# A decoder layer on one core: the turned rows of x kept in DRAM, and the FFN's residual added late

## The chip, the cores and the metric

The kernel runs on one core of one Trainium2 chip. A core has four engines that compute (TensorE for matmuls, VectorE, ScalarE and GpSimd, called PE, DVE, ACT and POOL in the profile) and SyncE (SP), which here issues nearly all DMAs. TensorE's results go to PSUM, and the others work on SBUF and PSUM. Times are microseconds on the device for one execution; the metric is the median of the runs.

## The reference, cut to what matters

One layer for 512 prompt rows and 8 sample rows of 2048 columns, in 32-bit floats:

```
z = rms_norm(x, g_mix)                       # x / sqrt(mean(x^2) + eps) * g
q, k, v, qi, ki, wi, u, ga, gb = split(z @ w_in)
attn = attention over the keys that an indexer (qi, ki, wi) picks
pool = trailing means of u over 2, 4, 8, 16 rows, less u, mapped per group
merged = sigmoid(ga + b_a) * (attn @ w_attn_out) + sigmoid(gb + b_b) * (pool @ w_pool_out)
h = x + merged @ w_out
y = h + relu(rms_norm(h, g_ffn) @ w_up)^2 @ w_down
return rms_norm(y, g_final), and q/k/v-side outputs
```

Two places of it matter here: x itself comes back in `h = x + ...`, long after z was made of it, and h comes back in `y = h + ...`.

## The kernel before, in words

Everything is held turned: a tile has 128 of the 2048 columns on the partitions and all 520 rows along its free side, as two halves of 260 (256 prompt rows and 4 sample rows). There are 16 such tiles of x (`m`, 0 to 15). To keep 32-bit accuracy on fast matmuls, each weight and each moving tile is split into a high and a low half (ScalarE writes the high one, VectorE or GpSimd subtracts it for the low one), and a product is three matmuls with N=260 for each half of the rows: high by high, low by high, high by low.

**Opening.** SyncE loads the sample rows (`xs`) and four tiles of 128 prompt rows (`xt`). For each of these six row blocks ScalarE sums the squares (line 841, its product going into a PSUM bank), VectorE works out one over the root and multiplies the rows by it (1400). TensorE then turns a 128-column tile with six transposes (`x_turn`, 1982) into a PSUM bank; ScalarE reads it, times the gain, as the high half `zh` (857), VectorE makes the low half `zl` (1406), and TensorE uses both in the first unit of weights. A unit is a block of 128 output columns, 16 tiles deep (`unit`, 1921), with hooks: other work put behind the matmuls of a given tile. In the opening the hooks are the transposes of the tile three further on.

**Queries, keys and values** go through one list of events with due times (`qkv_timeline`), in which "vnat" is the turning back of v, four transposes, which VectorE copies to `vn` and the attention's next matmul (2152) uses.

**Output projection** (`merged @ w_out`, 16 units). VectorE adds a unit's PSUM bank to the tile of x and so makes h in `z2` (`add_product`, 1705). x has been overwritten with z long before, so x is loaded again: ScalarE issues strided loads of 128 columns (`residual_in`, 1046), TensorE turns them in a hook after matmul 12 of each unit (`residual`, 2247), and ScalarE copies the result to `z2` (1060). h is also stored to `residual_scratch` in DRAM. The squares of h are summed for the second norm: two matmuls with a matrix of ones (`square_sums`, 2267) give the sum for each row on all 128 partitions, and VectorE turns this 128x520 block into one over the mean square (`inverse_variance`, 1786).

**FFN.** It runs in 64 sets of 7 products each (`PRODUCT`), a seven-product scheme for 2x2 blocks: 32 sets of the up half, whose result goes to `ffn_scratch` in DRAM, and 32 of the down half: eight groups of four sets, where set `c` of a group adds to output tiles 4c to 4c+3 of `h`. Products alternate between PSUM banks, and in the down half VectorE reads each product out of its bank and adds it to `h` (1813). In the first four down sets the four first reads of an output tile are added not to `h` but to the residual, loaded by SyncE in four blocks of 128x4x520 (`residual_load`, 712). SyncE's queue is a hand-written order: per set the weights, a store of FFN results or operands of the next group (`operand_load`, 706), each behind the wait that frees its place.

## Time and profile before

| | |
|---|---|
| median of 3 runs | 2784.74 us (2783.96 to 2785.22) |
| the profiled execution | 2783.02 us, its span 2781.3 us, 52020 instructions |
| mean granted TensorE clock | 0.993 |
| PE busy (matmuls) | 2704.3 us, 97% of the span |
| PEld (weight loads) | 2633.8 us, 95% |
| DVE | 1870.9 us, 67% |
| ACT | 1087.5 us, 39% |
| POOL | 540.2 us, 19% |
| DMA | 438.96 MB, mean 158 GB/s |

Busy time is the union of an engine's instructions. A share is an average over stages with different limits; a stretch is read by its own rows. The granted clock is the share of full speed (2.4 GHz) that TensorE was given.

### The profile page before, as it was taken

The page shows a single profiled execution, that of the slowest core. Times are in us where ns is not written, and L with a number is a line of the kernel's source. Part 1 is how long each engine was busy: PE and PEld are TensorE (multiplying, and loading weights), DVE is VectorE, ACT ScalarE, POOL GpSimd, SP SyncE. Part 2 cuts the span into 40 slices and gives each one's busy share as a digit, 9 for nine tenths or more (in the row PEclk, how much of TensorE's full clock was granted, in tenths as well). Part 3 has the DMA queues.
Part 4 walks back from the last instruction along what each step waited for, and adds up shares of the span by engine and source line. Part 5 has one row for each costly group of instructions (what it writes and reads, how often), then busy time and mean ns, then how long its engine had stood idle before and what let it go on. Part 6 is the DMA issues. An engine that isn't in the chain of part 4 may idle for free.

```text
span 2781.3 us, 52020 instructions
## 1 busy us (share of the span) xinstructions
PE 2704.3 (97%) x21946; PEld 2633.8 (95%) x21946; DVE 1870.9 (67%) x2482; ACT 1087.5 (39%) x1344; POOL 540.2 (19%) x216
## 2 busy tenths in 40 slices
PE   6999999999999999999999999999997999999998
PEld 5998999999999879999989999999997999999998
DVE  4666864664646304332159999999996888888887
ACT  5133223233232213323345556555553333333344
POOL 2433432333337433343310000000000000000000
PEclk9999999999999999999999999999999999999999
DMA  6233332332328444433325555565667565554542
GB/s 197 77 114 97 109 101 82 97 103 80 103 98 288 163 144 138 138 125 121 121 84 176 198 194 208 185 217 180 220 218 293 191 223 190 197 196 176 210 168 92
DMA packets 285658, 438.96 MB, mean 158 GB/s; under 512 B 10346, under 2 KB 200002, under 8 KB 280169
## 3 DMA queue, kind: packets, MB, share of 16 engines
q1 hardware_dynamic: 248979, 380.17, 40.2%
q10 hardware_dynamic: 29262, 30.28, 3.3%
q0 software_dynamic: 7200, 25.30, 2.6%
q8 instruction: 174, 2.85, 0.4%
q14 instruction: 43, 0.35, 0.0%
HBM read 352.11 MB, written 83.79 MB: 157 GB/s over the span
## 4 chain that ended last, share of the span: by engine, by line
PE 86%; issue 5%; DVE 3%; DMA 2%; POOL 2%; ACT 1%; SPq 0%; DVEq 0%; ACTq 0%; POOLq 0%
PE PP L1939 33%; PE PP L2321 22%; PE PP L2328 16%; PE AB L2328 6%; PE PP L1966 3%; POOL lo L1219 2%; PE AB L1951 1%; PE AB L2152 1%; DMA ffn_scratch<-fs 1%; PE AB L2206 1%; DMA qb<-q_scratch 1%; DVE prod L1638 1%; PE AB L2027 1%; PE AB L2143 0%; DVE lo L1739 0%
## 5 line engine op out<-in xcount | busy, mean ns | idle before, releaser
L1088 ACT ACTIVATE hi<-raw 128x1024 fp32r<-128x1024 f32 x448 | 475.2, 1062 | 660.1 <-PE PP L2321 220.9
L1219 POOL TENSOR_TENSOR lo<-raw,hi 128x2048 fp32r<-128x2048 f32 x104 | 479.6, 4612 | 785.9 <-ACT hi L820 785.9
L1739 DVE TENSOR_TENSOR lo<-raw,hi 128x1024 fp32r<-128x1024 f32 x448 | 545.4, 1218 | 34.9 <-PE PP L2321 27.0
L2328 PE MATMUL PP<-rg,hi 128*128 128x260 f32 x2560 | 465.8, 283 | 12.7 <-DVE h L1813 12.7
L1939 PE MATMUL PP<-zh,hi 128*128 128x260 f32 x2080 | 432.6, 289 | 2.0 <-DVE dheld L1429 1.1
L1939 PE MATMUL PP<-zh,lo 128*128 128x260 f32 x2080 | 419.8, 283 | 0.0
L1939 PE MATMUL PP<-zl,hi 128*128 128x260 f32 x2080 | 419.4, 283 | 0.0
L2328 PEld LDWEIGHTS PP<-rg,hi 128*128 128x128 f32 x2560 | 396.2, 189 | 13.6 <-issue 13.3
L2328 PE MATMUL PP<-rg,lo 128*128 128x260 f32 x1280 | 362.5, 283 | 0.0
L1939 PEld LDWEIGHTS PP<-zh,hi 128*128 128x128 f32 x2080 | 321.9, 189 | 9.6 <-issue 7.4
L1939 PEld LDWEIGHTS PP<-zh,lo 128*128 128x128 f32 x2080 | 321.6, 189 | 0.0
L1939 PEld LDWEIGHTS PP<-zl,hi 128*128 128x128 f32 x2080 | 321.3, 189 | 0.0
L820 ACT ACTIVATE hi<-raw 128x2048 fp32r<-128x2048 f32 x104 | 198.7, 1911 | 150.8 <-PE PP L1939 132.6
L2328 PEld LDWEIGHTS PP<-rg,lo 128*128 128x128 f32 x1280 | 241.6, 189 | 0.0
L2328 PE MATMUL AB<-rg,hi 128*128 128x260 f32 x1024 | 188.0, 283 | 3.0 <-DVE lo L1739 3.0
L2328 PEld LDWEIGHTS AB<-rg,hi 128*128 128x128 f32 x1024 | 158.6, 189 | 3.2 <-DVE lo L1739 3.2
L1813 DVE TENSOR_TENSOR h<-PP,h 128x520 f32<-128x520 f32 x148 | 103.2, 698 | 78.4 <-PE PP L2328 78.0
L2328 PE MATMUL AB<-rg,lo 128*128 128x260 f32 x512 | 145.2, 284 | 0.0
L831 ACT COPY held<-eps 1x1 f32<-1x1 f32 x49 | 9.1, 186 | 274.0 <-PE PP L1939 257.8
L1939 PE MATMUL PP<-mgh,hi 128*128 128x260 f32 x512 | 104.6, 285 | 0.0
L1939 PE MATMUL PP<-mgh,lo 128*128 128x260 f32 x512 | 103.1, 283 | 0.0
L1939 PE MATMUL PP<-mgl,hi 128*128 128x260 f32 x512 | 103.1, 283 | 0.0
(428 smaller groups left out, 5784.4 us busy)
## 6 DMA issues: line engine op xcount, KB each, us to landing
raw<-in_w_in_dram SPq DMA_DIRECT2D x36, 2048.0 KB, 8.1
raw<-in_w_up_dram SPq DMA_DIRECT2D x32, 2048.0 KB, 10.7
raw<-in_w_down_dram SPq DMA_DIRECT2D x32, 2048.0 KB, 8.2
ffn_scratch<-fs SPq DMA_DIRECT2D x32, 1820.0 KB, 7.4
rg<-ffn_scratch SPq DMA_DIRECT2D x56, 1040.0 KB, 10.4
raw<-in_w_out_dram SPq DMA_DIRECT2D x8, 2048.0 KB, 9.8
gates_scratch<-gst ACTq DMA_DIRECT2D x32, 260.0 KB, 3.2
...
```

The costliest lines, as they stand in the source:

```text
L820: act.activation(part(hi, kind, u), raw_unit(kind, u), ACT.Copy).then_inc(hi_done, 1)
L1088: act.activation(ring_hi(i), product_weights(s, pos), ACT.Copy).then_inc(up_hi, 1)
L1219: pool.tensor_tensor(part(lo, kind, u), raw_unit(kind, u), part(hi, kind, u).bitcast(F32), ALU.subtract)\
L1638: dve.tensor_tensor(prod[:, :], kv[:, g % 4, :], qb[:, b % 2, :], ALU.mult).then_inc(s_kvu, 1)
L1739: dve.tensor_tensor(ring_lo(i), product_weights(s, pos), ring_hi(i).bitcast(F32), ALU.subtract)\
L1813: ins = dve.tensor_tensor(acc, bank, onto, ALU.add)
L1939: mm = pe.matmul(PP[:, slot, f, 0:HC], w[:, k, P * e:P * e + P], a[:, f, :], start=(k == 0 and n == 0), stop=(k == nk - 1 and n == 2))
L1951: mm = pe.matmul(out, sta(stas[a], rows), mov(movs[b], rows), start=(n == 0), stop=(n == 2))
L1966: mm = pe.matmul(PP[:, u % 2, 0, 0:QI_N], w[:, k, :], a, start=(k == 0 and n == 0), stop=(k == KD - 1 and n == 2))
L2027: mm = pe.matmul(AB[:, 2 * e + f, 0:HC], wpg[:, g, k, P * e:P * e + P], poolT[:, 2 * g + k, f, :], start=(k == 0), stop=(k == 1))
L2321: mm = pe.matmul(out, w[:, k, :], a, start=(k == 0 and n == 0 and opens), stop=(k == KH - 1 and n == 2), skip_group_check=True)
L2328: mm = pe.matmul(out[:, e, :], w[:, k, P * e:P * e + P], slot[:, k, r, :], start=(k == 0 and n == 0 and opens), stop=(k == 3 and n == 2), ...
```

## The change

It does four things.

- *Opening.* Two tiles of prompt rows are loaded ahead of the sample rows, which now lie in one block of 36 partitions and take one pass, so there are five row blocks. ScalarE's squares go to a place in SBUF, and each block's mean square is kept (`norm_var`). After each turned tile ScalarE makes a second, plain copy (`xc`, three buffers), which SyncE stores to DRAM (`x_turned_scratch`). This copy is of x divided by its root mean square, so the root mean squares are kept too: VectorE puts them on diagonals (`rmsd`), six matmuls with ones spread them over the partitions (`norms_spread`), VectorE copies the block and SyncE stores it. The first unit uses the low halves of its weights four tiles later, and ScalarE's weight split in this loop moves from tile 5 to tile 7. While it waits for the rows of x, TensorE has no work, as before.
- *Output projection.* The reloading, turning and copying of x is gone. One load brings all turned tiles to `z2`, another the root mean squares, and VectorE multiplies tile by tile (`residual_in`) ahead of the addition.
- *Second norm.* The squares are summed into one column per row block, VectorE takes the reciprocal of single columns, ScalarE puts them on diagonals and six matmuls spread them; ScalarE copies the block to `rvar`. VectorE's part comes after product slot 6, before it was slot 8.
- *FFN.* In the first four down sets the first reads are plain copies by ScalarE, and nothing is added to them. The residual comes in 16 loads of 128x520 from the third down set on, one a set, and VectorE adds one a set in down sets 5 to 20, counted from 0 (`add_residual`). The final gain is loaded in set 56, before in 58. Besides, "vnat" is due one step earlier.

```
+OPENING_SETS = UP_SETS + 4
 ACT_READS = {e: n + 1 for n, e in enumerate(
-    e for e in PRODUCT if e[0] < UP_SETS and e[1] in (FIRST, SEVENTH, SIXTH, THIRD))}
+    e for e in PRODUCT if e[0] < OPENING_SETS and e[1] in (FIRST, SEVENTH, SIXTH, THIRD))}
 DVE_READS = {e: n + 1 for n, e in enumerate(
-    e for e in PRODUCT if e[0] >= UP_SETS or e[1] in (SECOND, FIFTH, FOURTH))}
+    e for e in PRODUCT if e[0] >= OPENING_SETS or e[1] in (SECOND, FIFTH, FOURTH))}
...
-    res = [at(f"res{n}", [P, 4, 2, HC], F32, o) for n, o in enumerate(DOWN_SLOT[7:10] + [ZS])]
+    res = [at(f"res{n}", [P, 2, HC], F32, o) for n, o in enumerate(
+        [ZS + 2080 * n for n in range(7)] + [61440] + [SM + 1312 + 2080 * n for n in range(6)] + [ZS, ZS + 2080])]
...
-    xs = at("xs", [4, 2, D], F32, R2 + 32768)
+    xs = at("xs", [36, D], F32, R2 + 32768)
+    squares = at("squares", [P, D], F32, R1 + 33280)
+    xc = [at(f"xc{n}", [P, 2, HC], F32, SM + o) for n, o in enumerate((1312, 3392, 5984))]
+    rmsb = at("rmsb", [P, 2, HC], F32, R2C + 17152)
+    rmsd = at("rmsd", [P, 4, P], F32, R2C + 28224)
+    rmsd_s = at("rmsd_s", [36, 36], F32, R2C + 26240)
...
-            ev.append((16 * (5 + jj) + 3.2, "vnat", jj))
+            ev.append((16 * (5 + jj) + 2.2, "vnat", jj))
...
-    X_ROWS = [(xs[:, f, :], 4 + f, 4, 4 if f == 0 else None) for f in range(2)] + \
-        [(xt[:, t, :], t, P, t) for t in range(4)]
+    X_ROWS = [(xt[:, t, :], t, P) for t in range(2)] + [(xs[:, :], 4, 36)] + [(xt[:, t, :], t, P) for t in (2, 3)]
...
-        sp.dma_start(xs[:, :, :], xsm).then_inc(s_x[4], 16)
-        sp.dma_start(xt[:, 0, :], xpr[:, 0, :]).then_inc(s_x[0], 16)
+        for t in range(2):
+            sp.dma_start(xt[:, t, :], xpr[:, t, :]).then_inc(s_x[t], 16)
+        sp.wait_ge(s_eps, 2)
+        for f in range(2):
+            sp.dma_start(xs[32 * f:32 * f + 4, :], xsm[:, f, :]).then_inc(s_x[4], 16)
...
-        sp.wait_ge(s_xT, KD)
+        for m in range(KD):
+            sp.wait_ge(s_xc, m + 1)
+            sp.dma_start(x_dram[m], xc[m % 3][:, :, :].rearrange("p f c -> p (f c)")).then_inc(s_xo[m % 3], 16)
+        sp.wait_ge(s_rsp, 2)
+        sp.dma_start(r_dram, rmsb[:, :, :].rearrange("p f c -> p (f c)")).then_inc(s_xr, 16)
...
-                load(n, par, wide_dst(par), wo[:, :, bass.ds(it * 512 + 256 * k, 256)])
+        for m in range(D_PAIRS):
+            n = N_D + m
+            slot_free(n)
+            load(n, n % 2, wide_dst(n % 2), wo[:, :, 256 * m:256 * m + 256])
+            if m == 1:
+                for k in range(3):
+                    sp.wait_ge(s_xo[k], 16 * len(range(k, KD, 3)))
+                sp.wait_ge(s_xr, 16)
+                sp.wait_ge(pe_halves, 4 * N_D - 2)
+                sp.dma_start(z2[:, :, :, :].rearrange("p m f c -> p m (f c)"),
+                             x_dram[:].rearrange("m p c -> p m c")).then_inc(s_xr, 16)
+                sp.wait_ge(s_ml, KD)
+                sp.dma_start(rmsc[:, :, :].rearrange("p f c -> p (f c)"), r_dram).then_inc(s_xr, 16)
...
-        def residual_load(c):
-            sp.dma_start(res[c][:, :, :, :].rearrange("p m f c -> p m (f c)"),
-                         h_dram[4 * c:4 * c + 4].rearrange("m p c -> p m c")).then_inc(s_res[min(c, 1)], 16)
+        def residual_load(n):
+            if n >= 2:
+                sp.wait_ge(s_res[n % 2], 16 * (n // 2))
+            if n >= 14:
+                wait_read(sp, OPENING_SETS + n - 12, FIRST)
+            sp.dma_start(res[n][:, :, :].rearrange("p f c -> p (f c)"), h_dram[residual_tile(n)])\
+                .then_inc(s_res[n % 2], 16)
...
-                residual_load(3)
+            if 0 <= s - (OPENING_SETS - 2) < KD:
+                residual_load(s - (OPENING_SETS - 2))
...
-            if s == SETS - 6:
+            if s == SETS - 8:
...
-            act.activation(AB[0:rows_, :, :], row, ACT.Square, accum_out=ss[0:rows_, q:q + 1]).then_inc(s_ss, 1)
+            act.activation(squares[0:rows_, :], row, ACT.Square, accum_out=ss[0:rows_, q:q + 1]).then_inc(s_ss, 1)
...
+            if m >= 3:
+                act.wait_ge(s_xo[m % 3], 16 * (m // 3))
             act.activation(zh[:, m, :, :], x_banks(m), ACT.Copy, scale=vecT[:, m:m + 1]).then_inc(s_zh, 1)
-            if m == 5:
+            act.activation(xc[m % 3][:, :, :], x_banks(m), ACT.Copy).then_inc(s_xc, 1)
+            if m == 7:
                 split_high(2)
...
-            act.wait_ge(s_xrt, m + 1)
-            act.activation(z2[:, m, :, :], AB[:, 0:2, 0:HC], ACT.Copy).then_inc(s_xrd, 1)
-            if m < KD - 2:
-                residual_in(m + 2, m % 2)
...
                 return
-            if pos == THIRD:
+            if s >= UP_SETS:
+                act.activation(out_tiles(h, down_set(s)[1], pos), product_bank(s, pos), ACT.Copy).then_inc(s_ra, 1)
+            elif pos == THIRD:
...
+        def spread_inverse():
+            act.wait_ge(s_hss, 2)
+            for t in range(4):
+                act.activation(rspread[:, P * t:P * t + P], ident[:, :], ACT.Copy, scale=rstd[:, t:t + 1])
+            for f in range(2):
+                c = SEQ + 4 * f
+                ins = act.activation(rspread[0:4, c:c + 4], ident[0:4, 0:4], ACT.Copy, scale=rstd[0:4, 4 + f:5 + f])
+            ins.then_inc(s_hss, 1)
+
+        def inverse_in():
+            act.wait_ge(s_hss, 4)
+            act.activation(rvar[:, :, :], AB[:, 2:4, 0:HC], ACT.Copy).then_inc(s_hss, 1)
...
+            if m == 9:
+                for (_, q, rows_) in X_ROWS:
+                    s = slice(0, rows_)
+                    then(dve.tensor_tensor(rms[s, q:q + 1], norm_var[s, q:q + 1], rstd[s, q:q + 1], ALU.mult))
+                    dve.tensor_scalar(rmsd_s[:, :] if q == 4 else rmsd[:, q, :], ident[s, s], rms[s, q:q + 1], None,
+                                      ALU.mult).then_inc(s_xn, 1)
+        dve.wait_ge(s_rsp, 1)
+        dve.tensor_copy(rmsb[:, :, :], AB[:, 2:4, 0:HC]).then_inc(s_rsp, 1)
...
+        def residual_in(m):
+            then(dve.tensor_tensor(z2[:, m, :, :], z2[:, m, :, :], rmsc[:, :, :], ALU.mult))
+
+        dve.wait_ge(s_xr, 48)
+        residual_in(0)
         for m in range(KD - 1):
             add_product(m)
+            residual_in(m + 1)
             add_squares(m)
             if m:
                 ffn_input(m - 1)
...
-            then(dve.tensor_scalar(rvar[:, :, :], AB[:, 2:4, 0:HC], 1.0 / D, EPS, ALU.mult, ALU.add))
-            then(dve.reciprocal(rvar[:, :, :], rvar[:, :, :]))
+            order.mark(dve.tensor_scalar(var[:, 0:4], AB[:, 3, 0:4], 1.0 / D, EPS, ALU.mult, ALU.add))
+            then(dve.tensor_scalar(var[0:4, 4:6], AB[0:4, 3, 4:6], 1.0 / D, EPS, ALU.mult, ALU.add))
+            order.mark(dve.reciprocal(rstd[:, 0:4], var[:, 0:4]))
+            dve.reciprocal(rstd[0:4, 4:6], var[0:4, 4:6]).then_inc(s_hss, 1)
...
-                elif g == 0:
-                    dve.wait_ge(s_res[min(c, 1)], 48 if c else 16)
...
-                onto = out_tiles(res[c], 0, pos) if g == 0 and before_it is None else acc
-                ins = dve.tensor_tensor(acc, bank, onto, ALU.add)
+                ins = dve.tensor_tensor(acc, bank, acc, ALU.add)
             ins.then_inc(s_rd, 1)
 
+        def add_residual(n):
+            s = OPENING_SETS + n
+            wait_read(dve, s, THIRD)
+            dve.wait_ge(s_res[n % 2], 16 * (n // 2 + 1))
+            acc = h[:, residual_tile(n), :, :]
+            then(dve.tensor_tensor(acc, acc, res[n][:, :, :], ALU.add))
...
+            if pos == FIRST and 0 < s - OPENING_SETS <= KD:
+                add_residual(s - OPENING_SETS - 1)
...
+        def norms_spread():
+            pe.wait_ge(s_xn, 2 * NORMS)
+            for f in range(2):
+                pe.matmul(AB[:, 2 + f, HP:HC], ones[0:36, :], rmsd_s[:, 32 * f:32 * f + 4], start=True, stop=True)
+                for t in range(2):
+                    mm = pe.matmul(AB[:, 2 + f, P * t:P * t + P], ones[:, :], rmsd[:, 2 * f + t, :], start=True,
+                                   stop=True)
+            mm.then_inc(s_rsp, 1)
...
-        unit(1, "wide", z, [0, 0], ready=lambda k: pe.wait_ge(s_zl, k + 1), counts=4,
-             hooks={m - 3: (lambda m=m: x_turn(m)) for m in range(3, KD)})
+        def first_unit():
+            h_w, l_w = part(hi, "wide", 1), part(lo, "wide", 1)
+            late = 4
+            pe.wait_ge(hi_done, 2)
+            for k in range(KD + late):
+                if k < KD:
+                    pe.wait_ge(s_zl, k + 1)
+                    for n, a in enumerate(z(k)):
+                        for f in range(2):
+                            pe.matmul(PP[:, 1, f, 0:HC], h_w[:, k, :], a[:, f, :], start=(k == 0 and n == 0), stop=False)
+                if k == late:
+                    pe.wait_ge(lo_done, 2)
+                if k >= late:
+                    for f in range(2):
+                        mm = pe.matmul(PP[:, 1, f, 0:HC], l_w[:, k - late, :], zh[:, k - late, f, :], start=False,
+                                       stop=(k == KD + late - 1))
+                if k + 3 < KD:
+                    x_turn(k + 3)
+                elif k == KD:
+                    norms_spread()
+            mm.then_inc(pe_halves, 4)
+
+        first_unit()
 
         def state_windows():
...
-        def residual(it, k):
-            def go():
-                pe.wait_ge(s_xr[k % 2], it * 64 + 32 * (k // 2 + 1))
-                pe.wait_ge(s_xrd, it * 4 + (k + 1))
-                for t in range(4):
-                    pe.transpose(AB[:, t // 2, P * (t % 2):P * (t % 2) + P], xres[:, k % 2, t, :], ident[:, :])
-                for f in range(2):
-                    mm = pe.transpose(AB[:, f, HP:HC], xress[:, k % 2, f, :], ident[0:4, 0:4])
-                mm.then_inc(s_xrt, 1)
-            return go
-
...
             for f in range(2):
-                mm = pe.matmul(AB[:, 3 - f, 0:HC], ones[:, :], ssum[:, f, :], start=True, stop=True)
+                mm = pe.matmul(AB[0:4, 3, 4 + f:5 + f], ssum[:, f, HP:HC], ones[:, 0:1], start=True, stop=True)
+            mm.then_inc(s_hss, 1)
+
+        def inverse_spread():
+            pe.wait_ge(s_hss, 3)
+            for t in range(4):
+                pe.matmul(AB[:, 3 - t // 2, P * (t % 2):P * (t % 2) + P], ones[:, :], rspread[:, P * t:P * t + P],
+                          start=True, stop=True)
+            for f in range(2):
+                c = SEQ + 4 * f
+                mm = pe.matmul(AB[:, 3 - f, HP:HC], ones[0:4, :], rspread[0:4, c:c + 4], start=True, stop=True)
             mm.then_inc(s_hss, 1)
 
         UP_MOVING = {
@@ -2286,8 +2385,6 @@
                     pe.wait_ge(drained[0], DR_E)
```

Where instructions stand before and after, at three places. SyncE at the passage from the up half to the down half (`raw` are weights, `fs` FFN results to DRAM, `rg` operands of the first down group, `res` the residual). Before:

```order
L708 DMA rg5_83<-ffn_scratch 128x4x520
L713 DMA res0_88<-residual_scratch 128x4x520
L708 DMA rg6_84<-ffn_scratch 128x4x520
L628 DMA raw_49<-in_w_down_dram 128x8x512
L713 DMA res1_89<-residual_scratch 128x4x520
L713 DMA res2_90<-residual_scratch 128x4x520
L703 DMA ffn_scratch<-fs_73 128x3640
L628 DMA raw_49<-in_w_down_dram 128x8x512
L703 DMA ffn_scratch<-fs_73 128x3640
L713 DMA res3_91<-residual_scratch 128x4x520
```

SyncE at the same place, after:

```order
L735 DMA rg5_83<-ffn_scratch 128x4x520
L735 DMA rg6_84<-ffn_scratch 128x4x520
L644 DMA raw_49<-in_w_down_dram 128x8x512
L730 DMA ffn_scratch<-fs_73 128x3640
L644 DMA raw_49<-in_w_down_dram 128x8x512
L730 DMA ffn_scratch<-fs_73 128x3640
L735 DMA rg7_85<-ffn_scratch 128x4x520
L644 DMA raw_49<-in_w_down_dram 128x8x512
L735 DMA rg8_86<-ffn_scratch 128x4x520
L644 DMA raw_49<-in_w_down_dram 128x8x512
L744 DMA res0_88<-residual_scratch 128x520
```

The four blocks of residual are out of this stretch, and the first small one stands behind two more sets of weights. VectorE at the end of the opening's loop (`zl` are the low halves of z, `pmI`, `pmF` and `gidF` small tables for the sample's pages). Before:

```order
L1406 SCALAR_TENSOR_TENSOR zl_53<-AB,vecT_147,zh_52 128x520 x2
L1406 SCALAR_TENSOR_TENSOR zl_53<-PP,vecT_147,zh_52 128x520
L1413 TENSOR_SCALAR pmI_185<-pmI_185 128x1
L1414 CAST pmF_186<-pmI_185 128x1
L1415 CAST gidF_183<-tabG_182 128x8
```

VectorE there, after:

```order
L1453 TENSOR_TENSOR rms_216<-norm_var_219,rstd_215 128x1
L1454 TENSOR_SCALAR rmsd_114<-ident_164,rms_216 128x128
L1447 SCALAR_TENSOR_TENSOR zl_53<-AB,vecT_166,zh_52 128x520 x2
L1447 SCALAR_TENSOR_TENSOR zl_53<-PP,vecT_166,zh_52 128x520
L1447 SCALAR_TENSOR_TENSOR zl_53<-AB,vecT_166,zh_52 128x520 x2
L1447 SCALAR_TENSOR_TENSOR zl_53<-PP,vecT_166,zh_52 128x520
L1457 COPY rmsb_113<-AB 128x520
L1462 TENSOR_SCALAR pmI_204<-pmI_204 128x1
L1463 CAST pmF_205<-pmI_204 128x1
```

The last of the ten small operations for the norms stand in the loop, and the copy of the spread norms stands between the loop and the small tables. TensorE in the stage of queries, keys and values, around the turning back of v (`vT`; the unit's matmuls have `zh` and `zl`, those with `pT` and `pr` belong to the attention). Before:

```order
L1939 MATMUL PP<-zh_52,hi_50 128x260 x2
L1939 MATMUL PP<-zl_53,hi_50 128x260 x2
L1939 MATMUL PP<-zh_52,lo_51 128x260 x2
L2122 MATMUL AB<-ident_145,vT_133 128x128 x4
L2152 MATMUL AB<-pT_138,vn_134 64x128 x2
```

TensorE there, after:

```order
L2219 MATMUL AB<-ident_164,vT_152 128x128 x4
L2004 MATMUL PP<-zh_52,hi_50 128x260 x2
L2004 MATMUL PP<-zl_53,hi_50 128x260 x2
L2004 MATMUL PP<-zh_52,lo_51 128x260 x2
L2249 MATMUL AB<-pT_157,vn_153 64x128 x2
```

The four transposes now stand six matmuls ahead of the product that uses their copy, and stood right before it.

## Rows read from the trace of the kernel before

**Rows 1.** Windows: stretch, length, busy (instructions) per engine, PEclk, DMA share, GB/s

```profile
1400.00:1500.00 100.00, 89.15 (x696) 86.55 (x695) 72.28 (x71) 48.28 (x55) 6.40 (x2) 0.97 0.30 94
2100.00:2200.00 100.00, 87.23 (x693) 86.50 (x694) 77.23 (x81) 32.06 (x30) 0.00 (x0) 0.93 0.68 249
2200.00:2300.00 100.00, 100.00 (x837) 100.00 (x837) 85.61 (x90) 37.21 (x35) 0.00 (x0) 1.00 0.53 191
```

**Rows 2.** Timeline, VectorE, output projection: start, us, engine line operation [idle before, releaser]

```profile
1405.70 0.70 DVE L1709 TENSOR_TENSOR z<-PP,z 128x520 f32<-128x520 f32 x1 [9.34 <-PE PP L1939]
...
1418.08 0.70 DVE L1709 TENSOR_TENSOR z<-PP,z 128x520 f32<-128x520 f32 x1 [9.34 <-PE PP L1939]
```

**Rows 3.** Timeline of SyncE's queue: weight loads of sets at and behind the passage

```profile
2064.20 0.37 SPq L628 DMA_DIRECT2D raw<-in_w_down_dram  x1
...
2144.96 0.37 SPq L628 DMA_DIRECT2D raw<-in_w_down_dram  x1
...
2165.09 0.37 SPq L628 DMA_DIRECT2D raw<-in_w_down_dram  x1
...
2185.22 0.37 SPq L628 DMA_DIRECT2D raw<-in_w_down_dram  x1
```

**Rows 4.** Timelines of TensorE, ScalarE and VectorE at the passage

```profile
2091.17 0.40 PE L2328 MATMUL PP<-rg,hi 128*128 128x260 f32 x2
...
2117.07 1.72 ACT L1136 ACTIVATE fs<-qf 128x1820 fp32r<-128x1820 f32 x1 [8.68 <-DMA ffn_scratch<-fs]
...
2121.05 0.51 PE L2328 MATMUL AB<-rg,hi 128*128 128x260 f32 x2 [2.99 <-DVE lo L1739]
...
2134.08 0.70 DVE L1813 TENSOR_TENSOR h<-PP,res 128x520 f32<-128x520 f32 x1 [8.24 <-DMA res<-residual_scratch]
```

**Rows 5.** Windows, 5 us in the passage, columns as in the first group

```profile
2095.00:2100.00 5.00, 2.08 (x18) 1.87 (x16) 0.80 (x2) 1.41 (x2) 0.00 (x0) 1.00 1.05 394
```

**Rows 6.** Waits of TensorE, whole run: waiter, releaser, us in total, times, longest

```profile
PE PP L2328 <- DVE h L1813: 12.7, 3, 9.6
...
PE AB L2152 <- DVE vn L1580: 3.1, 4, 0.8
...
PE AB L2340 <- DMA gvec<-in_norm_final_g_dram: 2.4, 1, 2.4
```

**Rows 7.** Timelines of ScalarE, TensorE and VectorE in the opening

```profile
4.71 1.87 ACT L841 ACTIVATE AB<-xs 4x2048 f32<-4x2048 f32 x1 [2.60 <-DMA xs<-in_x_sample_dram]
...
14.88 1.86 ACT L841 ACTIVATE AB<-xt 128x2048 f32<-128x2048 f32 x1
...
17.10 1.86 ACT L841 ACTIVATE AB<-xt 128x2048 f32<-128x2048 f32 x1
...
21.62 1.11 PE L1988 MATMUL PP<-ident,xt 128*128 128x128 f32 x4 [13.09 <-DVE xt L1400]
...
26.63 0.80 PE L1939 MATMUL PP<-zh,hi 128*128 128x260 f32 x2 [0.90 <-POOL lo L1247]
...
33.60 1.91 ACT L820 ACTIVATE hi<-raw 128x2048 fp32r<-128x2048 f32 x1
...
49.41 0.76 DVE L1406 SCALAR_TENSOR_TENSOR zl<-PP,vecT,zh 128x520 fp32r<-128x520 f32 x1 [0.81 <-ACT zh L857]
...
52.30 0.48 PE L1939 MATMUL PP<-zh,hi 128*128 128x260 f32 x2 [1.11 <-DVE dheld L1429]
```

**Rows 8.** Tile views, issue to landing: xt; gates_scratch (380 to 800 us); residual_scratch

```profile
DMA to landing us min/median/max: 6.0/7.4/10.6
...
DMA to landing us min/median/max: 2.0/2.1/2.1
...
DMA to landing us min/median/max: 2.0/5.6/16.8
```

**Rows 9.** Timeline of VectorE at the start of the up half

```profile
1469.70 3.40 DVE L1789 RECIPROCAL rvar<-rvar 128x520 f32<-128x520 f32 x1
...
1477.29 1.22 DVE L1751 TENSOR_TENSOR raw<-raw 128x1024 f32<-128x1024 f32 x1 [1.46 <-DMA raw<-in_w_up_dram]
```

90 lines of the change are left out of this document (47 added, 43 removed).

## The prediction

> **What bounds the kernel now.** I read the busy time in stretches of 100 us first. Where nothing disturbs it, TensorE is busy for 100.00 of 100, with VectorE 14 us free and ScalarE 63 [rows 1], so a change pays only if it takes matmuls away or closes a hole in TensorE's time. The same rows show two of the holes: the first stretch of the FFN's up half (about 11 us idle), the passage from the up half to the down half (12.8 us idle, and a granted clock of 0.93) [rows 1]. Then I read the timelines of the places that the diff touches, in the order of the sizes of their terms: the output projection [rows 2], the passage [rows 3 to 5], two single waits of TensorE that the list of waits names [rows 6], the opening [rows 7, 8] and the start of the up half [rows 9]. The sum below goes against the profiled execution, 2783.0 us with its surroundings (span 2781.3); the median of the runs shown is 1.7 us above it.
>
> **Output projection: 14.0 us less.** Before, each of the 16 units holds six transposes of a residual tile. VectorE adds the products of two following units 12.38 us apart, each time after 9.34 us of waiting for TensorE [rows 2], so a unit takes 12.38. Without the six it is 96 matmuls. A down set is 168 matmuls of the same width in 20.13 us (2165.09 to 2185.22, [rows 3]), 0.1198 each, so 96 take 11.50. That is 0.88 a unit, 14.1 for 16, and I take 14.0. What replaces them: one 4.2 MB load of the turned x from DRAM, one load of the norms, and one product of 128x520 a unit on VectorE (0.70 by the addition of the same shape, [rows 2]), which lies in the 9.34 of waiting. The big load starts when the last unit but one of the merge is through, since its place is free only then. At the 394 GB/s that a full queue gave [rows 5] it takes 11 us; the first product of the stage comes 11.5 us after the stage begins, and TensorE needs the bank back only after two units (23 us). Nothing waits for it. If that cover failed, the price would be the time by which the load overruns those 23 us.
>
> **Passage to the down half: 19.7 us less.** SyncE issues one weight load a set, each when the last weights of a set have been split, so these issues are a clock of the sets. From 2064.20 to 2144.96 are three sets, 80.76 us; three steady sets are 60.39 [rows 3]. The passage loses 20.4. The cause is in the rows of that place: VectorE stood 8.24 us until the residual had landed, and TensorE waited 12.7 us in all for VectorE's additions [rows 4, 6]; ScalarE stood 8.68 us until an earlier FFN store had landed (2117.07), which held TensorE 2.99 us until 2121.05 [rows 4]. Both wait for transfers behind a full queue. The rest, 20.4 - 12.7 - 3.0 = 4.7, I put down to the clock that fell after these holes (0.93 over that stretch, [rows 1]). The change takes four residual loads of 1 MB out of that queue. The first reads of each output tile no longer add anything, and for four of the seven products ScalarE copies them to h (about 0.70 each, with 63 us of 100 free, [rows 1]). The residual comes in 16 loads of 260 KB, from the third down set on, one a set, and is added three sets (60 us) after each load is issued. That addition, 0.70 a set for 16 sets, lies in VectorE's free time: 14.4% of 20.13 is 2.9 us a set [rows 1].
> What is late next is the same FFN store. Three of the residual loads stood ahead of it, 3.2 MB, at 394 GB/s 8.1 us [rows 5]; so ScalarE gets it at about 2109 instead of 2117. Before, TensorE started 4.0 us after that landing (2121.05 less 2117.07). Without the earlier stalls the product in question is the ninth of the down half, due 8 x 2.87 us after the first one (2091.17, [rows 4]), at 2114.1; 2109 + 4.0 is 2113. The margin is 1 us, so I leave 0.7 of the 20.4 for it. The bounds: 20.4 if nothing is left, 13 if the store comes 3 us later than I reckon and the clock falls once more (about 4 of the 4.7).
>
> **Two single waits: 5.5 us less.** The final gain is issued two sets (40 us) earlier; before, TensorE waited 2.4 us for it [rows 6], and I take 2.5 with the restart. And in the stage of queries, keys and values the four transposes of v stand one step, six matmuls (0.72), earlier. In each of the stage's four passes TensorE waited 0.8 us for VectorE's copy behind them, 3.1 in all [rows 6]. The copy now ends about when it is wanted, so 0.72 of each goes: 2.9 to 3.1, I take 3.0. The transposes themselves need v's copy out of its bank, and are not held by it as long as that copy ends a step sooner than they began; no row of a wait stands there, so the end of the bound is 0 to 3.1.
>
> **Opening: 3.5 us more.** Row by row of x ScalarE takes 2.22 us (14.88 to 17.10, [rows 7]), and there are now five passes, not six: 2.2 less. But the first to come was the small sample block, at 4.71; now it is a whole tile of x. Tiles landed 6.0 us and more after their issue [rows 8]; issued at 0.8 and with nothing ahead, I take 6.5: 1.8 more. The wait for POOL's low halves (0.90) goes, since they are used four steps later: 0.9 less, and the four delayed thirds (0.24 each) let the transposes run 1.0 ahead. Against that: each tile now has a second ScalarE copy (0.70) between its transposes and VectorE's step, so the last VectorE step comes 0.7 later. A step of TensorE is six matmuls (0.72) and six transposes (0.88), 1.6 us, and a tile is needed two steps after its transposes: 3.2 less 1.5 for ScalarE and VectorE and 0.2 of hops left a slack of 1.5, and 0.8 is left now. Then ScalarE's weight split in the loop (1.91, [rows 7]) costs TensorE about 1.0, and the ten small VectorE operations in the middle (about 2.2) about 1.2. At the end VectorE now waits for six more matmuls (0.88, the same six shapes as in the output projection), copies the norms (0.70) and only then does the small work that ends in the memset for which TensorE already waits 1.11 us: from the end of the last VectorE step (49.41 + 0.76) to the next unit (52.30) it was 2.1 [rows 7], it will be 5.0: 2.9 more. Together -2.2 + 1.8 - 0.9 - 1.0 + 0.7 + 1.0 + 1.2 + 2.9 = 3.5. Bounds: -1 (the tile lands at 5, the small stalls are absorbed) and +7 (it lands at 7, and one fall of the clock costs 2 to 3).
> The squares of x are now written to SBUF, no longer to PSUM. ScalarE's pass over 128x2048 took 1.86 into PSUM and 1.91 from SBUF to SBUF [rows 7], so five passes cost 0.25 at most, which is inside the rounding. The Trainium skill speaks against this edit ("ScalarE: Activation LUTs", Step-by-step: what each stage is for: a destination in PSUM is quicker to reach for ScalarE than one in SBUF); it gives no figure, and by the two rows the term would be 3.75, not 3.5.
>
> **Start of the up half: nothing.** The residual copy that held ScalarE before the first weights goes (about 0.6 less). The 3.40 us reciprocal [rows 9] becomes four tiny operations, but two other hops come in its place (six diagonal products on ScalarE, six matmuls of 0.88 on TensorE). The reciprocal was not what ended last: a few us behind it VectorE stood 1.46 us for the second set's weights [rows 9]. Their load is issued when the eleventh low half is done, which the new small operations now delay by some 0.7. So -0.6 and +0.7. Bounds: -4 (the idle 11 us of the stretch, [rows 1], shrink by the reciprocal, the clock stays up) to +3.
>
> **Sum.** 2783.0 - 14.0 - 19.7 - 5.5 + 3.5 = 2747.3; with 1.7 for the median, 2749.0.
>
> **Rivals.**
> *The queue stays full at the passage.* Seven operand loads (1.06 MB each), three weight loads (2.1) and two FFN stores (1.9) are 17 MB of their own there. If they, and not the residual, are what the store waits behind, it lands at 2117 as before; TensorE waits 2117 + 4.0 - 2114.1 = 7 us and the clock falls once (about 4): 2749.0 + 11 - 0.7 = 2759. For it: the DMA share is 1.05 at the place [rows 5]. Against it: the longest stall, 8.24, waited for the residual by name. Chance 0.15.
> *The stores of x bind the opening (slower).* Each of three staging buffers is refilled only when its store has landed, and ScalarE waits for that ahead of z. Three steps are 4.8 us; 1.4 of ScalarE and 0.2 of hops leave 3.2 for a store. Beyond that, each of some 4.3 rounds is lengthened by the excess. Stores of this size landed in 2.0 to 2.1 in a quiet stretch, but some in 16.8 behind other traffic [rows 8]. At 16.8 it would cost 4.3 x 13.6 = 58, and 2807; it takes all of the gain from 11.6 on. Against it: the queue is nearly empty in that part of the opening. Chance 0.03.
> *The up half gains.* If the reciprocal did hold TensorE, another 4 us go: 2745. Chance 0.18.
> *TensorE stays at half clock longer in the opening.* It starts as cold as before, having nothing to do while the rows of x come (13.09 us idle, [rows 7]), and has new holes of 1 to 3 us. If the clock came up only at the end of the 30 us, 30 us at half speed instead of some 8 (two matmuls took 0.80 at 26.63 and 0.48 at 52.30, [rows 7]) would cost about 11: 2760. Chance 0.05.
> The forecast itself has 0.59.
>
> **How the numbers follow.** What a measurement of this kernel can tell from no change is about 0.2%, 5.6 us. The forecast's own bounds, with the terms not all at their ends at once, are 2742 to 2756. With the first rival above it (2759, and its own spread) the range is 2741 to 2761. Only the store rival ends slower, so faster has 0.95; slower 0.03; a mixture of leftovers that cancels the gain to within 5.6 us, 0.02.
>
> **What would show it.** Steps in the output projection 11.5 us apart, with no transposes in them. Weight loads 20.1 us apart through the whole passage, no wait of VectorE for the residual, and the granted clock at 1.00 there; a stall of a few us on the ninth product if the store is late. No wait for the gain or for the copy of v. The second weight unit starting some 3 to 4 us later than the 52.30 of [rows 7]. The prediction is wrong if the passage still shows a hole of more than 3 us, or if ScalarE waits for stores in the opening.

## The result

The changed kernel takes 2769.28 us (median of 7 runs, 2760.47 to 2772.52), the kernel before 2784.74 (7 runs, 2782.07 to 2785.35). The ratio is 0.9942, with a 95% interval of 0.993 to 0.9955. It is faster, as forecast, but by 15.5 us and not by 36: 2749.0 was forecast, with a range of 2741 to 2761, and the time lies above it. The profiled execution of the changed kernel took 2769.97, its span is 2768.2 (before: 2781.3).

Both traces can be compared at landmarks, work that both kernels do. The time of a landmark in the changed kernel less its time before is the sum of all that was lost or gained up to there, so the difference between two following rows is one term of the prediction.

| landmark (what stands there) | before | after | after less before | the stretch ending here | forecast |
|---|---|---|---|---|---|
| end of the opening (TensorE turns `kiS`) | 60.03 | 79.94 | +19.9 | opening +19.9 | +3.5 |
| sample attention (TensorE turns `Sall`) | 920.63 | 940.09 | +19.5 | queries, keys, values -0.45 | -3.0 |
| first matmul of the output projection | 1232.21 | 1252.47 | +20.3 | sample attention and merge +0.8 | 0 |
| first matmul of the up half | 1430.91 | 1437.00 | +6.1 | output projection -14.2 | -14.0 |
| first weight load of the down half | 2064.20 | 2071.64 | +7.4 | up half +1.35 | 0 |
| fourth weight load of the down half | 2144.96 | 2134.03 | -10.9 | passage -18.4 | -19.7 |
| first turning back of y | 2721.01 | 2707.65 | -13.4 | down half, with the gain -2.4 | -2.5 |

All but two of the terms came out within 1.4 us. The opening cost 16.4 us more than I had reckoned, and that is most of the 22.3 us by which the forecast column misses; the turning of v is another 2.5, and the other five together are 3.4.

### The opening after

TensorE's timeline of the opening: from the first transposes of x on, the instructions with a wait of more than 1 us ahead of them, and the landmark (start, us, engine line operation, in brackets the idle time before it and what ended it).

```profile
21.00 1.12 PE L2053 MATMUL PP<-ident,xt 128*128 128x128 f32 x4 [9.11 <-DVE xt L1440]
...
37.34 0.80 PE L2080 MATMUL PP<-zh,hi 128*128 128x260 f32 x2 [5.94 <-DVE zl L1447]
...
52.20 0.80 PE L2080 MATMUL PP<-zh,hi 128*128 128x260 f32 x2 [2.12 <-DVE zl L1447]
...
67.66 0.48 PE L2004 MATMUL PP<-zh,hi 128*128 128x260 f32 x2 [2.14 <-DVE dheld L1478]
...
79.94 0.22 PE L2110 MATMUL AB<-ident,kiS 64*8 64x64 f32 x1
```

The rows of x come as reckoned: the first transposes start at 21.00, before at 21.62 [rows 7]. Then there are three holes (TensorE idle), 5.94, 2.12 and 2.14 us, where the loop before had none over 1.2 [rows 7]. Behind each of them TensorE ran at a granted clock of 0.50, half speed, for a while (windows of 4 us; columns as in [rows 1]):

```profile
24.00:28.00 4.00, 4.00 (x20) 3.30 (x19) 2.02 (x3) 1.98 (x4) 1.88 (x2) 1.00 0.05 0
36.00:40.00 4.00, 2.66 (x12) 2.31 (x13) 2.28 (x3) 2.92 (x6) 0.00 (x0) 0.50 0.49 187
52.00:56.00 4.00, 3.80 (x17) 3.45 (x18) 1.48 (x3) 1.04 (x2) 0.00 (x0) 0.50 0.17 67
72.00:76.00 4.00, 4.00 (x20) 4.00 (x21) 0.23 (x1) 0.00 (x0) 3.93 (x1) 0.50 0.88 248
```

The same windows before have a granted clock of 1.00 throughout. (In the first window the clock reads 1.00 although a pair of matmuls still took 0.64: the cold start, which the kernel before has too, shows only in the durations.) From the durations of the matmuls (0.64 for a pair at half clock, 0.40 at full) the slow stretches run from 37.3 to 41, 52.2 to 58.5 and 68.7 to 78.7, some 20 us, of which about half is lost. So the 19.9 are, as an estimate, about 9 us of holes (11.2 with two of 0.5, less the 0.90 and 1.11 of the kernel before [rows 7]) and 10 us of clock.

What the first hole waits for stands in the timelines of SyncE's queue and of ScalarE:

```profile
17.99 3.75 SPq L657 DMA_DIRECT2D tabG<-in_page_table_dram  x8
21.79 0.44 SPq L659 DMA_DIRECT2D st<-in_state_pool_dram  x1
23.64 37.45 SPq L662 DMA_DIRECT2D x_turned_scratch<-xc  x16
...
35.23 0.69 ACT L885 ACTIVATE zh<-PP,vecT 128x520 fp32r<-128x520 f32 x1 [9.20 <-DMA x_turned_scratch<-xc]
```

ScalarE waited 9.20 us until the first store of x, issued at 23.64, had landed. The view of that tile, opening only:

```profile
DMA to landing us min/median/max: 2.0/2.0/11.5
```

And the view of `tabG`, the page table spread over the partitions:

```profile
DMA to landing us min/median/max: 6.1/8.2/11.9
```

The typical store of x lands in 2.0 us, the first in 11.5. Ahead of it on SyncE's queue stand the eight loads of `tabG`, 16x8 elements of 4 bytes each, 0.5 KB a load, and between them and the store the load of the pooling state `st`, 480 KB. The eight took 6.1 to 11.9 us to land, the state's load 12.6. From 24 to 28 us the DMA share was 0.05 and 0 GB/s were moved (the first window above): the queue was as good as empty in bytes, and not free.

### The other places after

The output projection, VectorE: the steps are 11.53 apart (1414.14 to 1425.67), where [rows 2] had 12.38; no transposes stand in it any more. Sixteen such steps are 13.6 us; the rest of the 14.2 is a wait of 0.57 us ahead of the first matmul of the up half, which is gone.

```profile
1414.14 0.70 DVE L1757 TENSOR_TENSOR z<-PP,z 128x520 f32<-128x520 f32 x1 [8.43 <-PE PP L2004]
...
1425.67 0.70 DVE L1757 TENSOR_TENSOR z<-PP,z 128x520 f32<-128x520 f32 x1 [8.43 <-PE PP L2004]
```

The passage, timelines of SyncE, ScalarE and TensorE:

```profile
2071.64 0.37 SPq L644 DMA_DIRECT2D raw<-in_w_down_dram  x1
...
2116.17 1.73 ACT L1158 ACTIVATE fs<-qf 128x1820 fp32r<-128x1820 f32 x1 [3.36 <-DMA ffn_scratch<-fs]
...
2126.12 0.48 PE L2425 MATMUL PP<-rg,hi 128*128 128x260 f32 x2 [1.47 <-ACT h L1132]
...
2134.03 0.37 SPq L644 DMA_DIRECT2D raw<-in_w_down_dram  x1
```

The windows of 100 us there, columns as in [rows 1]:

```profile
2100.00:2200.00 100.00, 98.53 (x822) 98.35 (x821) 79.93 (x78) 47.20 (x54) 0.00 (x0) 1.00 0.70 256
2200.00:2300.00 100.00, 100.00 (x837) 100.00 (x836) 88.80 (x96) 36.88 (x35) 0.00 (x0) 1.00 0.57 202
```

The three sets of [rows 3] take 62.39 us now (80.76 before, 60.39 when steady). TensorE is busy for 98.53 of 100 at clock 1.00, before 87.23 at 0.93 [rows 1]. ScalarE still waits for the FFN store, at 2116.17; that is 2108.7 on the clock of the trace before (7.44 us earlier), and I had reckoned about 2109.

The turning of v, TensorE:

```profile
462.94 0.63 PE L2219 MATMUL AB<-ident,vT 128*128 128x128 f32 x4 [0.41 <-DVE vS L1616]
```

And the line of it in the list of TensorE's waits, columns as in [rows 6]:

```profile
PE AB L2219 <- DVE vS L1616: 1.6, 4, 0.4
```

No wait for `vn` is left (3.1 us in [rows 6]); four waits ahead of the transposes are new.

### The profile page after: what moved, and what is told of

It is laid out like the page before. It is cut to its first block, busy times and chain, and to the rows that moved or that the text cites. A ratio compares the mean times of both kernels' runs of the same rounds, so it can differ in the third digit from the quotient of the medians.

```text
span 2768.2 us, 51928 instructions
## 1 busy us (share of the span) xinstructions
PE 2702.0 (98%) x21882; PEld 2634.1 (95%) x21882; DVE 1885.5 (68%) x2506; ACT 1093.1 (39%) x1363; POOL 540.6 (20%) x216
## 4 chain that ended last, share of the span: by engine, by line
PE 86%; issue 5%; DVE 3%; POOL 2%; DMA 2%; ACT 1%; DVEq 0%; SPq 0%; ACTq 0%; POOLq 0%
PE PP L2004 32%; PE PP L2418 23%; PE PP L2425 16%; PE AB L2425 6%; PE PP L2031 3%; POOL lo L1258 2%; PE AB L2016 1%; PE AB L2249 1%; PE AB L2303 1%; DMA qb<-q_scratch 1%; DVE prod L1687 1%; PE AB L2124 1%; PE AB L2233 0%; DMA x_turned_scratch<-xc 0%; PE AB L2240 0%
## 5 line engine op out<-in xcount | busy, mean ns | idle before, releaser
L2004 PE MATMUL PP<-zh,hi 128*128 128x260 f32 x2048 | 425.9, 289 | 2.1 <-DVE dheld L1478 2.1
L1866 DVE TENSOR_TENSOR h<-PP,h 128x520 f32<-128x520 f32 x148 | 103.2, 698 | 68.7 <-PE PP L2425 68.3
```

What stands on the lines that cost most here:

```text
L1866: ins = dve.tensor_tensor(acc, bank, acc, ALU.add)
L2004: mm = pe.matmul(PP[:, slot, f, 0:HC], w[:, k, P * e:P * e + P], a[:, f, :], start=(k == 0 and n == 0), stop=(k == nk - 1 and n == 2))
```

## The experiments

Each kernel is the changed one with the edit named. The end of the opening is the landmark of the table above, in that kernel's one profiled execution, which in e3 and e4 was the shortest of the four runs (2757.88 and 2757.31). The kernel before, run beside them, had medians of 2784.07 to 2784.47. "Less" below is the median against the 2769.28 of the changed kernel; the intervals of e3 and e4 overlap with its interval.

| | edit | median us | runs | ratio to before (95%) | end of the opening |
|---|---|---|---|---|---|
| | the changed kernel | 2769.28 | 7 | 0.9942 (0.993 to 0.9955) | 79.94 |
| e1 | small loads on GpSimd's queue | 2761.39 | 4 | 0.9913 (0.9896 to 0.9929) | 74.16 |
| e2 | six staging buffers | 2755.20 | 4 | 0.9896 (0.9879 to 0.9912) | 69.08 |
| e3 | ten small operations early | 2762.74 | 4 | 0.9928 (0.9911 to 0.9944) | 69.59 |
| e4 | TensorE busy while it waits | 2765.36 | 4 | 0.9938 (0.9922 to 0.9955) | 73.25 |
| e5 | eight small loads gone | 2753.12 | 4 | 0.9887 (0.9872 to 0.9902) | 67.15 |
| e6 | memset first | 2757.73 | 4 | 0.9907 (0.9892 to 0.9922) | 69.58 |
| e7 | one turning of v back | 2765.83 | 1 | none | 79.36 |
| e8 | e3 to e7 together | 2742.52 | 5 | 0.9851 (0.9838 to 0.9865) | 58.66 |
| e9 | e8 without e4 | 2747.99 | 4 | 0.9864 (0.9848 to 0.9879) | 59.49 |
| e10 | e8 and six buffers | 2741.46 | 5 | 0.9846 (0.9833 to 0.986) | 57.46 |

### Why the first stores land late: e1, e2, e5

e1, on SyncE (GpSimd issues the same loads ahead of its first subtraction):

```
-        sp.dma_start(tabI[:, :], page_table).then_inc(s_tab, 16)
...
-            for g in range(NPG):
-                sp.dma_start(tabG[16 * g:16 * g + 16, :],
...
-        sp.dma_start(st[:, :], st_in.rearrange("b r c -> (b r) c")).then_inc(s_st, 16)
         for m in range(KD):
...
+            if m == 10:
+                sp.dma_start(st[:, :], st_in.rearrange("b r c -> (b r) c")).then_inc(s_st, 16)
```

> The changed kernel with the nine small loads of the page table taken off SyncE's queue and issued by GpSimd, and the load of the pooling state put behind the eleventh store of x. Theory A: the stores of x land late (11.5 us instead of 2) because these small loads stand ahead of them on the same queue; then the stores land in 2 to 3 us, ScalarE's wait of 9.2 us and TensorE's of 5.9 us in the opening are gone, and with them some 2.5 us of half clock behind the hole: about 8 us less, 2761. Theory B: a store of 260 KB is slow in this part of the opening whatever stands ahead of it, and three staging buffers are too few; then the wait of 9.2 us stays and the time is 2769.

The stores land in 2.0 to 4.8 us, ScalarE waits for none of them, and the time is 7.9 us less, what theory A expected. But the opening now begins late. ScalarE's wait for a row block of x and TensorE's first transposes in e1:

```profile
17.73 1.91 ACT L863 ACTIVATE squares<-xt 128x2048 f32<-128x2048 f32 x1 [4.05 <-DMA xt<-in_x_prompt_dram]
...
27.52 1.11 PE L2054 MATMUL PP<-ident,xt 128*128 128x128 f32 x4 [15.57 <-DVE xt L1441]
```

And the view of the stores in e1, opening only:

```profile
DMA to landing us min/median/max: 2.0/2.0/4.8
```

The first transposes start at 27.52, 6.5 us later than in the changed kernel: issued from GpSimd, the small loads delay the rows of x instead of the stores (the slowest of the four loads of x landed after 17.1 us, in the changed kernel after 10.5). So the order on SyncE's queue alone does not decide, as theory A had it, but also what is under way from another queue. The Trainium skill has a rule that fits ("DMA: Bandwidth & Descriptors", Queues, rings and completion order): the increment by which a transfer reports its end lands only after all earlier writes of the same DMA engine, across its queues. The two traces are compatible with it; that it is what held the transfers is not shown, for no run here shows which DMA engines the small loads used, or why they take so long.

e2, staging (a store is issued when the one three before it has landed, so that ScalarE's wait moves three tiles back):

```
-    xc = [at(f"xc{n}", [P, 2, HC], F32, SM + o) for n, o in enumerate((1312, 3392, 5984))]
+    xc = [at(f"xc{n}", [P, 2, HC], F32, SM + o) for n, o in enumerate((1312, 3392, 5984))] + \
+        [at(f"xc{n + 3}", [P, 2, HC], F32, R2C + 7680 + 2080 * n) for n in range(3)]
...
-            if m >= 3:
-                act.wait_ge(s_xo[m % 3], 16 * (m // 3))
+            if m >= 6:
+                act.wait_ge(s_xo[m % 3], 16 * (m // 3 - 1))
```

> The changed kernel with six staging buffers for the copies of x instead of three, the loads in the order they had. Theories A and B: ScalarE no longer waits for the first store until the seventh tile, which comes at about 36 us, when the store has landed (35.1): the hole of 5.9 us in TensorE goes, about 8 us less, 2761; the landing of the first store stays at about 11.5 us. Theory C: the waits for stores are not what lengthens the opening, but the low clock and the second copy of each tile on ScalarE; then no more than 2 us go, 2767.

The first store still takes 11.1 us to land, ScalarE waits 2.18 for it instead of 9.20 (its timeline in e2), TensorE's first hole is gone, and the time is 14.1 us less, more than the 8 expected.

```profile
34.38 0.69 ACT L890 ACTIVATE zh<-PP,vecT 128x520 fp32r<-128x520 f32 x1 [2.18 <-DMA x_turned_scratch<-xc]
```

e5, the page table as one load of 8 rows, spread by TensorE:

```
-            for g in range(NPG):
-                sp.dma_start(tabG[16 * g:16 * g + 16, :],
...
+            pe.wait_ge(s_tabg, 1)
+            pe.transpose(AB[:, 1, 0:NB], tabR[:, :], ident[0:NB, 0:NB]).then_inc(s_tabg, 1)
```

> The changed kernel with eight of the nine small loads taken away: of the page table only one load of 8 rows is left, and TensorE spreads it over the partitions with one small transpose behind the first unit. Three staging buffers, the pooling state where it was. Theory A (the stores of x wait behind the small loads; taken to another queue the same loads made the rows of x late by 6.5 us instead): both delays are gone, the stores land in 2 to 3 us, the rows of x come as before, TensorE's hole of 5.9 us goes and the second small unit starts at about 58 instead of 67.7: 2755. Theory D: it is the load of the pooling state (480 KB, 12.6 us to landing) that the stores wait for; then the wait of 9.2 us stays: 2769.

With the eight loads gone, and the load of the state where it was, both delays are gone: the first transposes start at 20.47, ScalarE waits 1.19 us for the first store, and the time is 16.2 us less, near the 2755 of theory A. Theory D (the state's load) falls: it stands where it stood and now lands in 7.9 us instead of 12.6. ScalarE's wait in e5:

```profile
26.70 0.69 ACT L882 ACTIVATE zh<-PP,vecT 128x520 fp32r<-128x520 f32 x1 [1.19 <-DMA x_turned_scratch<-xc]
```

And the view of the stores, opening only:

```profile
DMA to landing us min/median/max: 2.0/2.0/3.5
```

### The other two holes: e3, e6

e3, VectorE:

```
-            if m == 9:
+            if m == 2:
                 for (_, q, rows_) in X_ROWS:
```

> The changed kernel with the ten small VectorE operations for the norms put behind tile 2 instead of tile 9. There VectorE waits 9.6 us anyway, and GpSimd's subtraction of the weights is over. If these operations are what made the hole of 2.1 us at 52 us (the first one took 1.73 us while GpSimd's subtraction ran), the hole goes and TensorE stays at full clock from 52 to 58 us: about 5 us less, 2764. If the hole only moves to another place: 2769.

The hole of 2.12 us is gone, with the slow stretch behind it; 6.5 us less, about as expected. Why ten operations of 0.14 to 0.29 us made that hole stands in the timelines of GpSimd and VectorE in the changed kernel:

```profile
45.08 4.57 POOL L1258 TENSOR_TENSOR lo<-raw,hi 128x2048 fp32r<-128x2048 f32 x1 [19.19 <-ACT hi L847]
...
47.93 1.73 DVE L1453 TENSOR_TENSOR rms<-norm_var,rstd 128x1 f32<-128x1 f32 x1
49.70 0.29 DVE L1454 TENSOR_SCALAR rmsd<-ident,rms 128x128 f32<-128x128 f32 x1
49.90 0.15 DVE L1453 TENSOR_TENSOR rms<-norm_var,rstd 128x1 f32<-128x1 f32 x1
```

The first of them took 1.73 us, its twins 0.15. It ends at 49.66, and GpSimd's subtraction ends at 49.65. In e3, with no subtraction beside them, all five of that line took 0.14 to 0.15. The operation has both its inputs in SBUF, and GpSimd's instructions read and write no PSUM bank in this trace. The Trainium skill says ("SBUF — State Buffer", SBUF: two separate sides) that a VectorE operation with two SBUF inputs and a GpSimd operation that reads SBUF share one pair of ports as an exclusive lock; the trace agrees.

e6, VectorE:

```
+        dve.wait_ge(s_zl, KD)
+        dve.memset(dheld[:, 0:1], 0.0).then_inc(drained[0], 1)
         dve.wait_ge(s_rsp, 1)
         dve.tensor_copy(rmsb[:, :, :], AB[:, 2:4, 0:HC]).then_inc(s_rsp, 1)
...
-        dve.wait_ge(s_zl, KD)
-        dve.memset(dheld[:, 0:1], 0.0).then_inc(drained[0], 1)
```

> The changed kernel with VectorE's memset that frees a bank for the second unit moved ahead of the copy of the spread norms and the small table operations, right behind the last step of the loop. If this order costs what the profile shows, TensorE's wait of 2.1 us at 67 us goes and so does the half clock from 69 to 79 us (about 5 us): 7 less, 2762. If the copy and its store are awaited elsewhere at once: 2 less or none, 2767 to 2769.

The wait is gone and so is the slow stretch behind it (window of e6, to be set beside that of 72 us above):

```profile
72.00:76.00 4.00, 4.00 (x36) 4.00 (x35) 0.00 (x0) 0.00 (x0) 0.45 (x1) 1.00 1.10 348
```

11.6 us less, against 7 expected. e2, e3, e5 and e6 each take more than their own hole: in their profiled executions the opening is 10 to 13 us shorter although each removes only one of the three. Most of the rest is clock behind holes that stay. The last hole in e3 and the middle one in e6, TensorE, each with the window behind it:

```profile
61.89 0.47 PE L2004 MATMUL PP<-zh,hi 128*128 128x260 f32 x2 [2.15 <-DVE dheld L1478]
...
64.00:68.00 4.00, 4.00 (x37) 4.00 (x35) 0.23 (x1) 1.54 (x1) 2.38 (x1) 1.00 1.06 361
...
51.48 0.51 PE L2080 MATMUL PP<-zh,hi 128*128 128x260 f32 x2 [2.13 <-DVE zl L1447]
...
52.00:56.00 4.00, 4.00 (x34) 3.46 (x33) 1.62 (x4) 2.38 (x4) 0.00 (x0) 1.00 0.21 78
```

The same two holes, 2.1 us long, were followed by 6.3 and 10 us at half speed in the changed kernel and by about as much in e7; the middle one by about 3.5 us in e1, e2 and e5 and by none in e4 and e6, the last one by about 3.5 us in e1, e2, e4 and e5 (in e5 it is 1.7 us long) and by none in e3. In e6 the missing stretch lies ahead of the edit in time, so the edit can't have removed it: about 3 of the 10.4 us that e6's opening gains are not the memset's. The gains can't be added up, and what one edit is worth by itself is known only to within these stretches.

### The clock at the start: e4, e9

e4, TensorE:

```
+        def warm(n):
+            for _ in range(n):
+                pe.transpose(AB[:, 3, 0:P], ident[:, :], ident[:, :])
         pe.wait_ge(s_const, 1)
+        warm(36)
         pe.wait_ge(s_vec, 64)
...
+        for n in range(NORMS - 1):
+            pe.wait_ge(s_xn, n + 1)
+            warm(10)
         pe.wait_ge(s_xn, NORMS)
```

> The changed kernel with transposes of the identity on TensorE (36 ahead of the first real one, 10 behind each row block of x) while it waits for the rows of x. Theory A: the granted clock is at full speed from the first real transpose on, but the fourth tile still waits for the first store's landing, so what is gained before it is waited away there: 0 to 3 us less, 2766 to 2769. Theory C (the low clock of the opening is what costs): TensorE's steps of 2.2 us shrink to 1.5 and the half-speed stretches behind it go: about 10 us less, 2759.

The first real transposes run at full speed (a group of four takes 0.66 instead of 1.12), and the hole behind the third tile grows from 5.94 to 9.35. It ends at 36.73, in the changed kernel at 37.34: what is gained ahead of it is waited away, as theory A said. That the opening still ends 6.7 us earlier comes from behind it, where the kernels are alike: no slow stretch at the second hole, a short one at the third. The median is 3.9 us less, and the two kernels' runs overlap. TensorE at e4's hole:

```profile
36.73 0.80 PE L2088 MATMUL PP<-zh,hi 128*128 128x260 f32 x2 [9.35 <-DVE zl L1447]
```

e9 has all the edits of e8 but this one:

> All the edits together but without the transposes of the identity: TensorE does nothing while it waits for the rows of x, as in the changed kernel. If the cold start costs only the steps until the clock is up (four or five steps of 2.2 us instead of 1.55), 2 to 4 us more than with them: 2744.5 to 2746.5. If the hole behind the first tiles lets the clock fall once more, 6 us or more: 2748 and above. If nothing of it reaches the end: 2742.5.

The median is 5.5 us above e8's, between my two cases. The traces do not bear that out as a matter of the opening: it ends at 59.49 in e9 and 58.66 in e8, 0.8 us apart, and neither has a slow stretch there after the start. 4.4 us of the difference between the two profiled executions lie between 917 and 1230 us, in the merge, where the kernels are alike; that stretch took 311.6 us in the profiled execution before, 312.4 after, 311.6 in e7, 308.6 in e8, 313.0 in e9 and 308.4 in e10. In e9 TensorE waited there for GpSimd's low halves 2.2 us and 3.1 for nothing that the profile shows, in e8 0.4 and 1.6, and the first 20 us had a granted clock of 0.86 against 0.91; together that is about the 4.4. What brings these waits in one execution and not in another is open. So what the idle wait of TensorE costs, once the holes are gone, is 0.8 us by the trace and at most 5.5 by the medians.

### The turning of v: e7

```
-            ev.append((16 * (5 + jj) + 2.2, "vnat", jj))
+            ev.append((16 * (5 + jj) + 2.2 + jj, "vnat", jj))
```

> The changed kernel with only the first of the two turnings of v in each pass one step earlier; the second one is back where it stood before the change. If my term of 3.0 us failed because the second one now waits for VectorE's copy of v (0.4 us and the work that no longer fits beside it, four times), the four waits are gone and the stage is 2.4 us shorter than in the changed kernel. If it failed for another reason: no difference in that stage.

The two landmarks in e7, TensorE:

```profile
79.36 0.22 PE L2110 MATMUL AB<-ident,kiS 64*8 64x64 f32 x1
...
937.04 0.44 PE L2286 MATMUL AB<-ident,Sall 128*128 128x128 f32 x2 [3.24 <-DVE Sall L1693]
```

From the end of the opening to `Sall` it takes 857.68 us, the changed kernel 860.15, the one before 860.60: 2.5 us less than after the change and 2.9 less than before, near the 3.0 of the prediction. In each pass v is turned twice. The first turning gained its 0.72 us a step earlier; the second stood behind VectorE's copies for the attention, and the step around it, from one product with `vn` to the next, took 7.82 us instead of the 7.21 that it takes before and in e7; four times 0.61 is the 2.5. e7 has one run, and its time lies among those of the changed kernel; the rows of the stage carry this, not the time.

### Together: e8, e10

> All the edits on the opening together on top of the changed kernel: no small table loads, the ten operations for the norms behind tile 2, the memset ahead of the copy, transposes of the identity while TensorE waits for the rows of x, and the second turning of v back in its old place. If the four causes add up: 14 for the late stores with their clock, 5 for the ten operations, 5 for the end, 3 for the clock at the start, 2.4 for v, with some of it counted twice: 2745 (2741 to 2750), so that the opening costs about what the kernel before took. If the second copy of each tile on ScalarE is a cost of its own, the loop's steps stay longer than 1.6 us and the time is 2755.

2742.52, with the opening at 58.66, 1.4 us shorter than before the change:

```profile
58.66 0.22 PE L2117 MATMUL AB<-ident,kiS 64*8 64x64 f32 x1
```

The steps of the loop are 1.5 us with the second copy of each tile on ScalarE, before 1.57, so 2755, the case in which that copy is a cost of its own, did not come; no run leaves the copy out. Of the 26.3 us between the spans of the changed kernel and e8, 21.3 are the opening, 2.3 the stage of v and 3.8 the merge named above; 1.1 came back in other places.

> All the edits together, and six staging buffers. There ScalarE still waited 2.2, 0.4 and 0.8 us for stores, and TensorE 1.55 us at 29 us. If that wait of TensorE came from the stores: 1 to 2 us less, 2741. If it came from the ten small VectorE operations behind tile 2: the same 2742.5.

TensorE's wait at 29 us falls from 1.55 to 0.74, the opening ends 1.2 us earlier, and the median is 1.1 lower, as expected; the intervals of e8 and e10 overlap. Both beat the two kernels: 0.985 of the time before.

## Why the prediction was right or wrong

**Output projection: right.** -14.2 against -14.0. The big load (15.0 us to landing, 11 reckoned) and the product on VectorE were hidden, as reckoned.

**Passage: right in mechanism, 1.3 us too much.** -18.4 against -19.7. The store came when I had said; the stall that I gave 0.7 us was 1.5, and TensorE ended up waiting for ScalarE's new copies behind it, not for VectorE. The clock stayed up, so the rival of a full queue (2759) did not come.

**Final gain: right.** -2.4 against -2.5.

**Turning of v: wrong.** The step that failed is that the transposes "are not held by it as long as that copy ends a step sooner than they began". For the second turning of each pass it does not: 0.41 us of waiting, and 0.6 lost in the step. With that turning back in its place the stage is 2.9 us shorter than before the change (e7). No row showed a wait there, and I took that as leave for the better end of 0 to 3.1.

**Sample attention and merge: 0 forecast, +0.8.** The stretch is the same code in all kernels and took 308.4 to 313.0 us in the profiled executions.

**Up half: 0 forecast, +1.35.** It lies inside the bounds (-4 to +3). The rival that this place gains did not come.

**Opening: wrong, by 16.4 us, and in three steps.** The first is ScalarE's wait for the stores, which the sum had at nothing and the rival "The stores of x bind the opening" had with a chance of 0.03. The rival's mechanism was right (ScalarE waits ahead of z until a staging buffer's store has landed), the reason against it was wrong: "the queue is nearly empty in that part of the opening". By bytes it was. The prediction had named the sign itself, "if ScalarE waits for stores in the opening"; it waited 9.20 us. A row that spoke for the rival stood in the trace before, and was not among those I had read: the load of the pooling state, 480 KB, issued behind the same small loads, took 11.8 us to land (the view of that tile before):

```profile
DMA to landing us min/median/max: 11.8/11.8/11.8
```

Its price was wrong too: I had multiplied a lateness by 4.3 rounds, and only the first stores were late (11.5 less 3.2, times 4.3, would be 36; the hole was 5.94). And I had misread its row: the 16.8 us in [rows 8] are of a 1 MB load of the residual; the stores of 260 KB to that tensor took 2.0 to 7.8. With 7.8 the same formula gives about 20 us, 2769; that this is the measured time would be luck, for the time came about another way.

The second is the ten VectorE operations, of which the sum let "about 1.2" through; one of them stood 1.73 us behind GpSimd, and the hole was 2.12. The third is the end. From the end of the last VectorE step of the loop to the next unit I had reckoned 5.0 us; it was 6.06, to 67.66 from the end of this step:

```profile
60.84 0.76 DVE L1447 SCALAR_TENSOR_TENSOR zl<-PP,vecT,zh 128x520 fp32r<-128x520 f32 x1 [1.18 <-ACT xc L886]
```

The squares of x, written to SBUF, were not a cause: ScalarE's passes took 1.90 to 1.91 us, into PSUM before 1.86, as reckoned.

What all three share is the clock. I priced each hole by its length and added one fall of the clock, 2 to 3 us, at an end of the range; behind the three holes it was about 2, 3 and 5 us. The rival that names the clock ("TensorE stays at half clock longer in the opening", 0.05, 2760) had its price about right, 11 us against 10, and not its course: the clock came up between the holes and fell again. The two rivals were priced apart and came together, which put the time above the range. The trace before had the pattern at the passage, where I did use it: 12.7 + 3.0 us of holes and 4.7 of clock.
